# Two sets of input buffers for the gated per-layer embedding phase of a two-layer encoder

**Profile.** The page is one execution under the profiler, slowest core; times in us unless marked ns, Lnnn a source line. Parts: engine busy times, 40 slices in busy tenths (PEclk is TensorE's granted clock), DMA queues, the critical chain, the costliest instruction groups (busy, mean ns, idle before and its releaser), DMA issues.

```text
span 1818.4 us, 26393 instructions; the slowest of 8 cores (1804.8 to 1818.4 us)
## 1 busy us (share of the span) xinstructions
PE 1373.5 (76%) x7048; PEld 544.1 (30%) x7048; DVE 899.1 (49%) x1536; ACT 1156.7 (64%) x1531; POOL 603.5 (33%) x711
## 2 busy tenths in 40 slices
PE   0478879866777778777777777777777777799866
PEld 0123334321423223322322322332232232233322
DVE  1256546214445645645644654564564465467612
ACT  1133222335578878868877887886887888778232
POOL 1100000434044344334434433433443443333234
PEclk9779889976999998989989998998999999899889
DMA  9840000001000000000000000000000000500123
GB/s 217 110 72 1 0 1 7 6 13 35 24 24 24 1 13 24 13 12 16 21 1 24 24 1 12 24 13 12 24 13 1 24 13 1 105 1 1 35 78 97
DMA packets 59437, 51.77 MB, mean 28 GB/s; under 512 B 2336, under 2 KB 46496, under 8 KB 59296
## 3 DMA queue, kind: packets, MB, share of 16 engines
q1 hardware_dynamic: 42928, 33.84, 6.2%
q0 software_dynamic: 16368, 16.25, 6.1%
HBM read 57.95 MB, written 8.39 MB: 36 GB/s over the span
## 4 chain that ended last, share of the span: by engine, by line
PE 45%; ACT 19%; DVE 15%; issue 10%; DMA 6%; POOL 4%; DVEq 0%; ACTq 0%; POOLq 0%
PE ps L175 45%; DVE rrow L175 9%; ACT gbuf L175 9%; DMA Win<-a_w_in 3%; ACT ebuf L175 3%; POOL abuf L175 3%; ACT lnv L175 3%; ACT spb L175 3%; ACT sqb L175 1%; DVE abuf L175 1%; DVE xh L175 1%; DMA Wg<-a_w_group 1%; DMA abuf<-pT 1%; DVE Vt L175 1%; DVE szc L175 1%
## 5 line engine op out<-in xcount | busy, mean ns | idle before, releaser
L175 POOL TENSOR_TENSOR abuf<-ebuf,gbuf 128x512 bf16<-128x512 f32 (+2 forms) x320 | 369.7, 1155 | 732.2 <-ACT gbuf L175 545.8
L175 DVE CAST rrow<-ps 1x512 bf16<-1x512 f32 (+4 forms) x576 | 339.7, 590 | 380.6 <-ACT gbuf L175 324.5
L175 ACT ACTIVATE gbuf<-ps 128x1024 f32<-128x1024 f32 (+2 forms) x320 | 283.7, 887 | 92.5 <-PE ps L175 87.4
L175 ACT ACTIVATE ebuf<-ps 128x1024 f32<-128x1024 f32 (+2 forms) x320 | 286.0, 894 | 61.3 <-PE ps L175 37.8
L175 ACT ACTIVATE spb<-ebuf 128x1024 bf16<-128x1024 f32 (+2 forms) x320 | 296.1, 925 | 21.6 <-ACT ebuf L175 0.7
L175 PE MATMUL ps<-spb,cstb 128*128 128x512 bf16 (+3 forms) x640 | 180.9, 367 | 85.4 <-DVE rrow L175 81.3
L175 DVE TENSOR_TENSOR abuf<-ebuf,gbuf 128x512 bf16<-128x512 f32 (+2 forms) x320 | 197.5, 617 | 49.6 <-ACT gbuf L175 40.5
L175 PE MATMUL ps<-KT,zeros 128*128 128x512 bf16 x648 | 203.6, 415 | 0.1
L175 PE MATMUL ps<-abuf,Vt 128*64 128x512 bf16 (+3 forms) x640 | 124.0, 377 | 81.2 <-DVE Vt L175 27.4
L175 PE MATMUL ps<-xh,Win 128*128 128x512 bf16 x512 | 126.6, 411 | 52.1 <-DMA Win<-a_w_in 33.3
L175 PE MATMUL ps<-rrow,cstb 1*128 1x512 bf16 (+4 forms) x576 | 105.6, 360 | 49.8 <-DVE rrow L175 49.8
(11 more groups left out here) (75 smaller groups left out, 1654.4 us busy)
## 6 DMA issues: line engine op xcount, KB each, us to landing
xT_sb<-xT SPq DMA_DIRECT2D x32, 256.0 KB, 15.1
stg<-w_kv_s SPq DMA_DIRECT2D x16, 512.0 KB, 3.9
stg<-b_w_in_s SPq DMA_DIRECT2D x16, 512.0 KB, 3.9
outT<-xT_sb SPq DMA_DIRECT2D x32, 256.0 KB, 2.4
Win<-a_w_in POOLq DMA_DIRECT2D x8, 512.0 KB, 8.7
Wout<-a_w_out POOLq DMA_DIRECT2D x1, 2048.0 KB, 26.4
Wgate<-ple_gate_w POOLq DMA_DIRECT2D x1, 2048.0 KB, 38.8
xh<-b_w_out POOLq DMA_DIRECT2D x1, 2048.0 KB, 16.2
```

What stands on the lines that cost most here:

```text
L175: return lambda e: getattr(e, name)(*a, **k)
```

**Starting point.**

| what | value |
|---|---|
| time, median of 2 runs | 1819.04 us (1818.78 to 1819.29) |
| the profiled execution's own time | 1819.4 us |
| its span, slowest of 8 cores (core 1) | 1818.4 us |
| spans of the 8 cores | 1804.8 to 1818.4 us |
| mean granted TensorE clock, core 1 | 0.912 |
| busy: PE / ACT / DVE / POOL | 1373.5 / 1156.7 / 899.1 / 603.5 us |
| embedding phase of layer 0 | from about 319.7 to 421 us |
| embedding phase of layer 1 | from about 1709.5 us to the end |

**Task.**

```python
def reference(x, p, a_norm, a_w_in, ..., ple_w, ple_gate_w):
    for i in range(DEPTH):
        if i < N_A:                       # layer 0: pooling mixer
            h = rms_norm(x, a_norm[i])
            x = x + pool_mixer(h, a_w_in[i], a_w_group[i], a_scale[i], a_w_out[i])
        else:                             # layer 1: stick-breaking attention
            ...
            o = stick_breaking_attention(q, k_sh, v_sh)
            x = x + (o * jax.nn.silu(z)) @ b_w_out[j]
        x = x + (p[i] @ ple_w[i]) * jax.nn.sigmoid(x @ ple_gate_w[i])
    return x
```

**Patch.** A second set of buffers for `p` and for the cast `x` is taken from tiles that are free at that time. Even token tiles use the first set, odd ones the second. The loads and casts of tile 0 come first; those of tile tt+1 stand in the queues at the start of tile tt. No operation is added or left out.

```diff
+        def bufs(tt):
+            alt = (tt % 2 == 1) and ('x1b2' in B)
+            return ((B['x1b2'], B['x1b2k'], B['pb2'], B['pb2k']) if alt else (B['x1b'], B['x1bk'], B['pb'], B['pbk']))
+
+        def prep(tt):
+            x1b, x1bk, pbs, pbks = bufs(tt)
+            t0 = tt * TT
+            for kc in range(2):
+                P.op('pool', I('dma_start', out=pbs[kc], in_=pT_d[layer, kc * 128:(kc + 1) * 128, t0:t0 + TT]),
+                     writes=wk(pbks[kc]), dma=True)
+            for c in range(NC_):
+                P.op('act', I('activation', out=x1b[c], in_=xap(c, tt), func=AF.Copy),
+                     reads=[xk(c, tt)], writes=wk(x1bk[c]))
+
+        prep(0)
         for tt in range(NTT):
             t0 = tt * TT
-            for kc in range(2):
-                P.op('pool', I('dma_start', out=B['pb'][kc], in_=pT_d[layer, kc * 128:(kc + 1) * 128, t0:t0 + TT]),
-                     writes=wk(B['pbk'][kc]), dma=True)
-            for c in range(NC_):
-                P.op('act', I('activation', out=B['x1b'][c], in_=xap(c, tt), func=AF.Copy),
-                     reads=[xk(c, tt)], writes=wk(B['x1bk'][c]))
+            x1b, x1bk, pbs, pbks = bufs(tt)
+            if tt + 1 < NTT and 'x1b2' in B:
+                prep(tt + 1)
             for n in range(NC_):
                 ba = next_bank()
                 bg = next_bank()
-                mm_group(... B['pb'][kc] ...)
-                mm_group(... B['x1b'][kc] ...)
+                mm_group(... pbs[kc] ...)
+                mm_group(... x1b[kc] ...)
...
+            if tt + 1 < NTT and 'x1b2' not in B:
+                prep(tt + 1)
...
         B0 = dict(...
+                  x1b2=[y2[0][:, c, :] for c in range(NC_)], x1b2k=[f'y0.{c}' for c in range(NC_)],
+                  pb2=[pooled[1][:, k, :] for k in range(2)], pb2k=['pooled1.0', 'pooled1.1'],
...
                 B1 = dict(...
-                                 'pst.0': ['ebuf0'], 'pst.1': ['ebuf0']},
+                                 'pst.0': ['ebuf0'], 'pst.1': ['ebuf0'], 'pb2.0': ['gbuf0'], 'pb2.1': ['gbuf0']},
+                          x1b2=[KT2[1][:, cc * TT:(cc + 1) * TT] for cc in range(4)] + [QT2[1][:, cc * TT:(cc + 1) * TT] for cc in range(4)],
+                          x1b2k=[f'KT1.{cc}' for cc in range(4)] + [f'QT1.{cc}' for cc in range(4)],
+                          pb2=[gbuf[0].bitcast(BF16)[:, 1, k * TT:(k + 1) * TT] for k in range(2)],
+                          pb2k=['pb2.0', 'pb2.1'],
```

More of the change, by code:

```diff
@@ L318, in ple_phase @@
                 bg = next_bank()
[L319 to L322, removed]
+                mm_group(ps[:, ba, :], [(Wple[:, kc, n * 128:(n + 1) * 128], pbs[kc]) for kc in range(2)],
+                         f'ps{ba}', B['wplek'] + pbks)
+                mm_group(ps[:, bg, :], [(Wgate[:, kc, n * 128:(n + 1) * 128], x1b[kc]) for kc in range(NC_)],
+                         f'ps{bg}', B['wgatek'] + x1bk)
                 j = n % 2
```

**Effect.** Faster: a run takes 3.5% less time than it did.

| | before | after |
|---|---|---|
| time, median | 1824.46 us (10 runs, 1817.55 to 1876.52) | 1760.25 us (11 runs, 1755.26 to 1831.08) |
| ratio of after to before (which runs: below) | | 0.9645, 95% interval [0.9614, 0.9676] |
| profiled execution, its span | 1819.4, 1818.4 us | 1761.01, 1759.7 us |
| mean granted clock, core 1 | 0.912 | 0.924 |
| spans of the 8 cores | 1804.8 to 1818.4 us | 1746.6 to 1759.7 us |

The kernel is faster by 3.2 to 3.9% by the interval. In some executions, whatever the kernel, the cores of one die are granted a lower clock and take longer; the ratio leaves these out (two of before, three of after), and the others lie between 1817.55 and 1833.75 us before and between 1755.26 and 1762.35 us after.

A forecast was written before the change was run, and what follows sets the result against it. TensorE was taken to bound each layer's gated-embedding phase wherever it has its inputs. Sum: 1819 - 45.6 (idle) - 13 (slow matmuls) + 1 (stalls) = about 1761 us, range 1756 to 1770.

The forecast's parts named there:

- The idle time, 45.6 us, read as wholly on the path: At tile boundaries of both serialised layers, TensorE idles 20.9 us and 24.7 us; all 45.6 us should go.
- Second price of the gap, the half clock behind it: After each boundary gap the clock is 0.50 for over 3 us; six tiles lose about 13 us, to be regained.
- The load of `p` ends last, the casts of `x` sooner: At layer 1's tile boundaries, the casts of x end earlier than the DMA of p lands, so the DMA ends last.
- Second set of buffers and a place in the queues: Loads and casts of tile tt+1, issued at the start of tile tt, have 17 us to finish; TensorE should run on.
- Added casts ahead of the sigmoids: Eight casts, about 4.8 us on ScalarE, precede the sigmoids of tiles 1 and 2; 0 to 3 us of stalls expected.
- The strongest rival, half clock for a TensorE without rests (1860 us): Six tiles held at half clock, 34 us each instead of 19.6, about 1860 us; slower by over 2% had chance 0.01.
- the start of the first tile of layer 1: It was to keep its slow start, since the output projection ahead still feeds TensorE in drips.

**Why the prediction was right.**

The forecast was 1761 us; the median is 1760.25 us and the profiled execution took 1761.01 us. Its sum was: the time before, less 45.6 us in which TensorE waited at tile boundaries, less 13 us of slow matmuls after those waits, plus 1 us for new stalls. Mechanism and sizes were right. That it meets the measured time to the microsecond is luck: the slow matmuls were worth 14.1 us, the stalls were none, and the rest of the kernel took 1 us more, and these small misses nearly cancel.

**The main cause.** Before, TensorE stood still at each of the six inner tile boundaries (three in each layer) because the load of `p` for the next tile was issued behind GpSimd's last adds and landed 7 to 9 us after the last matmul; the casts of `x` to bf16 came late too, but ended sooner than the load. The change puts loads and casts one tile earlier, where a whole tile of matmuls covers them. In the traces TensorE's waits for these loads fall from 20.9 + 24.7 = 45.6 us to none, and every tile behind such a boundary, which used to start at a granted clock of 0.50, runs at 1.00. From the start of the run of matmuls that leads into the phase to the phase's last matmul, layer 0 took 417.94 - 304.18 = 113.8 us before and 84.7 us after; the phase of layer 1 took 1811.61 - 1709.50 = 102.1 us before and 71.5 us after. That is 29.1 + 30.6 = 59.7 us; the spans differ by 58.7, so all the rest of the kernel together moved by 1 us.

**The idle time, 45.6 us, read as wholly on the path: right.** The layers are serialised, and it came back in full.

**Second price of the gap, the half clock behind it, reckoned at about 13 us: right in kind and size.** By the trace: 59.7 - 45.6 = 14.1 us came from matmuls that ran faster. By experiment: with the boundaries of before left in place but filled with 192 useless matmuls, the clock behind them was 1.00 instead of 0.50, and the kernel took 0.9932 [0.9909, 0.9955] of the time of before, 8 to 17 us less (1808.72 us against 1819.91). Each of the six gaps thus cost about 2 to 2.4 us of lost rate beyond its own length (about 12 us by the experiment, 14.1 by the traces, over six). The Trainium skill, "TensorE: Matmul & The Clock Gate", section "Wait — 56ns, not 53.3ns?", gives start-to-start times of 426.7 ns cold and 215.7 ns warm for 512 columns. The traces agree: 320 - 80 = 240 matmuls of layer 1 take from 1701.02 to 1752.99 us at a granted clock of 1.00 (2.4 GHz), 0.217 us each, and in the kernel before four take from 1738.70 to 1740.41 us at 0.50 (1.2 GHz), 0.43 us each.

**The load of `p` ends last, the casts of `x` sooner: right, and it matters.** At the first boundary of layer 1 before, the casts ended at 1734.00 us and the load landed at 1737.76. Had only the loads been moved early, the sigmoid and eight casts (0.6 + 4.25 us) would have held TensorE: measured, 4.6 us idle at each boundary, 1800.91 us, a gain of 20 us. With only the casts moved early the DMA still lands last: 1821.79 us, no gain. The profile named the DMA alone as what ended the wait; the casts would have ended it next.

**Second set of buffers and a place in the queues.** The prediction spoke of them together. The experiments part them: two sets filled at the old place in the order of the code took 1823.71 us (1.002 of before). A load that stands behind the last adds and a cast behind the last sigmoid start no sooner for having somewhere to go: with two sets and the old order the first load at layer 1's first boundary was issued at 1732.29 us, against 1732.00 in the kernel before.

**Added casts ahead of the sigmoids, 0 to 3 us of stalls: none came.** They delayed VectorE's first product of the tile, which ended 6.3 us into it (342.79 - 336.50) where 6.8 was reckoned; the half microsecond is the eight casts, 4.26 us where 4.8 was put. TensorE needs that PSUM bank again only at the fifth output chunk, 8.6 us in (345.14), and ran through without a wait.

**The strongest rival, half clock for a TensorE without rests (1860 us): did not happen.** The stretches after show 1.00 through all tiles but the start of the first tile of layer 1. There the output projection ahead feeds TensorE in drips (before 1676 us one matmul of 0.38 us every 0.6 us), and the clock kept its 0.50, as forecast.

**Open:** not tried was how much later in the tile the loads and casts could stand before the gain falls off, nor a cure for the slow start of the first tile of layer 1 (19.55 us against 17.3).

**What to carry to other kernels.**

Where an engine waits at a tile boundary, line up all inputs of the next tile by their ends: moving the last one early gains only down to the next, moving another gains nothing, and the full gain comes when all are moved. A second buffer is a permit, not a prefetch; the operations must also be placed in their engine's queue ahead of the work that would block them. Here two sets without that gave nothing, and 59 us with it. Price a gap on TensorE by its length plus the slow matmuls that follow it, here 7 to 9 us plus 2 to 2.4.

**What the runs showed of the hardware that was not expected.**

The clock stayed at 1.00 after the short remnants of idle time in the kernel with filled gaps (0.6 to 1.7 us), while in the kernel with early loads alone it was 0.55 after 4.6 us of rest. A gap need not be closed completely to spare TensorE the slow restart; here 192 matmuls with no use paid for themselves.

But a gap that looks short can bring the half clock too. In the kernel before, just ahead of the last 64 matmuls of the output projection in layer 0, TensorE waited 2.2 us for a VectorE product after work at a granted clock of 1.00, and the 4 us behind that wait ran at 0.57:

```profile
304.18 1.30 PE L175 MATMUL ps<-y,Wout 128*128 128x512 bf16 x3 [2.17 <-DVE y L175]
...
304.20:308.20 4.00, 4.00 (x11) 1.49 (x12) 0.47 (x1) 0.00 (x0) 0.00 (x0) 0.57 0.25 38
```

The kernel after has the same wait (2.2 us) and 0.60 over the 4.2 us behind it: a loss that this change leaves in place. Whether the length of the gap alone decides between the two cases was not tested.
